# Moving a hybrid decoder's bulk transfers to SyncE and reordering the sample rows' steps

**Profile.** One profiled execution on the slowest core, in us unless ns is written; L12 is line 12 of the kernel. 1 busy time (PEld: TensorE's weight loads), 2 busy tenths in 40 slices (PEclk: granted clock), 3 DMA queues, 4 the chain that ended last, 5 costly groups with the idle time before them and its releaser, 6 DMA issues.

```text
span 951.3 us, 23907 instructions; the slowest of 8 cores (929.9 to 951.3 us)
## 1 busy us (share of the span) xinstructions
PE 777.1 (82%) x8246; PEld 524.6 (55%) x8246; DVE 587.9 (62%) x1157; ACT 490.7 (52%) x927; POOL 272.4 (29%) x380
## 2 busy tenths in 40 slices
PE   1686499869899867888979699999899888989584
PEld 1454266545657545565746458575667456565431
DVE  5874837418566644847656275748576585867554
ACT  4373555326446443645544365747557465655443
POOL 8201213202122514543122113122122464541220
PEclk9897679979989898998989799999999889899877
DMA  8992272943407384265669653041404355341212
GB/s 186 180 233 75 34 162 41 121 134 72 147 18 195 68 207 120 70 183 127 196 180 155 193 171 107 7 149 24 145 19 135 68 157 132 113 111 43 74 20 91
DMA packets 113285, 110.90 MB, mean 117 GB/s; under 512 B 78512, under 2 KB 87616, under 8 KB 112416
## 3 DMA queue, kind: packets, MB, share of 16 engines
q0 software_dynamic: 10128, 33.28, 19.4%
q10 hardware_dynamic: 16768, 54.83, 17.0%
q1 hardware_dynamic: 86272, 21.27, 10.4%
HBM read 96.57 MB, written 38.77 MB: 142 GB/s over the span
## 4 chain that ended last, share of the span: by engine, by line
PE 50%; DVE 14%; DMA 14%; issue 10%; ACT 5%; POOL 3%; SPq 2%; ACTq 1%; DVEq 1%; POOLq 0%
PE P_bank L382 37%; PE Q_bank L382 12%; DMA y<-xo 5%; DMA scr_g<-g 3%; DVE wout L784 2%; SPq L1130 2%; DMA SB<-scr_v 2%; DMA hgs<-SA 2%; DMA gF<-scr_g 2%; DVE mixT L1620 1%; POOL rs L1714 1%; DVE xo L1532 1%; ACT ga L1239 1%; DVE attG L1415 1%; ACT ga L1359 1%
## 5 line engine op out<-in xcount | busy, mean ns | idle before, releaser
L382 PE MATMUL P_bank<-hT,win 128*128 128x256 bf16 x2432 | 299.7, 281 | 26.5 <-ACT sz L1365 20.6
L382 PEld LDWEIGHTS P_bank<-hT,win 128*128 128x128 bf16 x2432 | 237.4, 100 | 69.9 <-issue 29.9
L382 PE MATMUL P_bank<-wout,mixT 128*128 128x512 bf16 x512 | 131.6, 419 | 8.1 <-DVE mixT L1428 5.4
L382 PE MATMUL P_bank<-win,hT 128*128 128x512 bf16 (+1 forms) x512 | 104.0, 356 | 1.0 <-ACT vtok L1351 1.0
L382 PEld LDWEIGHTS P_bank<-wout,mixT 128*128 128x128 bf16 x512 | 51.9, 105 | 80.5 <-issue 36.1
L1714 POOL TENSOR_TENSOR rs<-rs,sz 128x512 f32<-128x512 f32 x48 | 58.6, 1223 | 83.9 <-ACT rs L1338 79.6
L1620 DVE SCALAR_TENSOR_TENSOR mixT<-Q_bank,pp,rs 128x256 bf16<-128x256 f32 x96 | 41.5, 478 | 54.6 <-POOL rs L1714 54.4
L382 PEld LDWEIGHTS P_bank<-win,hT 128*128 128x128 bf16 x512 | 51.1, 104 | 38.1 <-issue 14.9
L1398 DVE TENSOR_TENSOR hT<-P_bank,pp 128x1024 bf16<-128x1024 bf16 x32 | 39.1, 1223 | 39.6 <-PE P_bank L434 39.4
L1658 POOL CAST SbH<-S 128x192 bf16<-128x192 f32 x48 | 17.9, 373 | 158.8 <-DVE S L1458 158.8
L1351 ACT ACTIVATE vtok<-P_bank 128x512 bf16<-128x512 f32 x48 | 28.5, 596 | 44.7 <-PE P_bank L382 34.3
(11 more groups left out here) (300 smaller groups left out, 1558.5 us busy)
## 6 DMA issues: line engine op xcount, KB each, us to landing
xo<-xp ACTq DMA_DIRECT2D x16, 512.0 KB, 6.4
y<-xo ACTq DMA_DIRECT2D x16, 512.0 KB, 7.0
xt<-y ACTq DMA_DIRECT2D x16, 512.0 KB, 5.6
xt<-xp ACTq DMA_DIRECT2D x14, 512.0 KB, 6.3
xo<-y ACTq DMA_DIRECT2D x14, 512.0 KB, 6.1
yp<-xo ACTq DMA_DIRECT2D x14, 512.0 KB, 3.1
win<-w_in POOLq DMA_DIRECT2D x9, 512.0 KB, 16.7
win<-wb_in ACTq DMA_DIRECT2D x9, 512.0 KB, 5.7
```

What stands on the lines that cost most here:

```text
L382: return pe.matmul(out, lhsT=lhsT, rhs=rhs, start=start, stop=stop, skip_group_check=True)
```

**Old kernel.**

| | us |
|---|---|
| median of the kernel's runs | 955.9 |
| lowest and highest run | 951.27, 1012.14 |
| profiled execution, its own time | 952.34 |
| its span, on core 6, the slowest | 951.3 |
| spans of the eight cores | 929.9 to 951.3 |
| TensorE busy (share of the span) | 777.1 (82%) |
| VectorE busy | 587.9 (62%) |
| ScalarE busy | 490.7 (52%) |
| GpSimd busy | 272.4 (29%) |
| mean granted TensorE clock, core 6 | 0.892 of full speed |
| moved by DMA | 110.90 MB, mean 117 GB/s |

**Reference program.**

```python
# two layers of: x + W_out(concat[HGRN2 group, GLA group, S5 group]) on rmsnorm(x)
def mixer_layer(x, s_hg, s_gla, s_re, s_im, ...):
    h = rmsnorm(x, norm_g)
    p = jnp.einsum('btd,de->bte', h, w_in).astype(f32)     # 1024 -> 25 units of 128 columns and rb
    qa, fa, ia, za, qb, kb, vb, zb, rb, uc, zc = jnp.split(p, _split_points(), axis=-1)
    ...
    o_a, s_hg_new = gated_recurrence(q_a, k_a, ia, log_f, s_hg)
    o_a = head_rmsnorm(o_a, hg_norm_g).reshape(bsz, t, A_WIDTH) * jax.nn.silu(za)
    o_b, s_gla_new = gated_recurrence(qb * B_DK ** -0.5, kb, vb, log_g, s_gla)
    o_b = head_rmsnorm(o_b, gla_norm_g).reshape(bsz, t, B_WIDTH) * jax.nn.silu(zb)
    y_c, s_re_new, s_im_new = s5_ssm(uc, A, B, C, D, log_dt, s_re, s_im)
    y_c = jax.nn.gelu(y_c)
    y_c = y_c * jax.nn.sigmoid(y_c @ w_glu + b_glu)
    o_c = y_c * jax.nn.silu(zc)
    mix = jnp.concatenate([o_a, o_b, o_c], axis=-1)
    return x + jnp.einsum('bte,ed->btd', mix, w_out), s_hg_new, s_gla_new, s_re_new, s_im_new
# x_prompt (8, 2048, 1024) and x_sample (128, 1, 1024) both go through the two layers
# and through a last rmsnorm; every recurrent state is an output too
```

**Modification.** The loads of `xt` and `xo` and the stores of `y0` and `yp` are issued by SyncE (SP) instead of ScalarE, at other places of the order. The casts of the layer-1 `w_in` move from iterations 2 to 5 (groups 0 and 1 in iteration 2) to the start (groups 0 and 1) and iterations 2 to 4; the layer-1 `w_out` is no longer cast to `wb_out` in iteration 8 and copied by SP, but cast straight into SBUF in iteration 9. The sample rows' GELU is run by ScalarE before its switch to the tables of Ln and Exp, with VectorE's steps around it moved to match. GpSimd's transfers of the samples' inputs (`pool_s_move`) go behind the S5 additions and carries of the block, and the transfers of the samples' GELU and of their first state go ahead of `pool_rz`. `dve_yfin` moves behind the second `dve_mix`.

```diff
--- before.py
+++ after.py
@@ -143,7 +143,6 @@
         scr_gs = dscr("scr_gs", [2, 8, 16, 16], BF16)
         wb_in = dscr("wb_in", [25, 128, 1024], BF16)
         wb_rb = dscr("wb_rb", [128, 128], BF16)
-        wb_out = dscr("wb_out", [128, 8192], BF16)
         tb_B = dscr("tb_B", [128, 4096], BF16)
         tb_C = dscr("tb_C", [128, 2304], BF16)
         tb_C2 = dscr("tb_C2", [128, 2048], BF16)
@@ -244,7 +243,7 @@
 
 
         names = ["kload", "prm0", "prm1", "big0", "big1", "kf", "tmag", "tsin", "trot", "kcopy", "w2load", "wgload", "gfload", "tab", "out_r", "out_C", "out_C2", "out_B", "out_T", "tabinB", "tabinC", "tT_in", "tzero",
-                 "w0_rb", "w1_rb", "w0_out", "w1_out", "wcast", "wocast", "x_in0", "x_in1", "xo_in0", "xo_in1", "y_out0", "y_out1", "state_out",
+                 "w0_rb", "w1_rb", "w0_out", "w1_out", "wcast", "x_in0", "x_in1", "xo_in0", "xo_in1", "y_out0", "y_out1", "state_out",
                  "xsq", "xln", "xstat", "xs_rdy", "u_wr", "u_rd", "g_wr", "g_rd",
                  "lnf", "gsp1", "gsp2", "e1h", "e2h", "ega", "hscan", "gscan", "qt_rdy", "kt_rdy",
                  "dcp", "s_st", "s_bf", "s_zero", 
@@ -1030,6 +1029,14 @@
         def begin_wgl():
             pool.dma_start(out=wgl[:, :, :, :].rearrange("p l k c -> p l (k c)"), in_=w_gl.rearrange("l p k -> p l k")).then_inc(sm["wgload"], 16)
 
+        def pool_weights(k):
+
+            if k == 0:
+                pool.dma_start(out=wb_rb, in_=w_rb[1]).then_inc(sm["wcast"], 16)
+            for a in (5 * k, 5 * k + 3):
+                e = a + 3 if a == 5 * k else a + 2
+                pool.dma_start(out=wb_in[a:e], in_=w_in[1, a:e]).then_inc(sm["wcast"], 16)
+
         def tables_rot():
 
             tr = sm["trot"]
@@ -1051,6 +1058,8 @@
                 pool.tensor_scalar(out=ANG[l], in0=ANG[l], scalar1=math.pi, scalar2=-math.pi, op0=ALU.min, op1=ALU.max).then_inc(tr, 1)
             begin_w(WGROUPS[3:])
             begin_wgl()
+            pool_weights(0)
+            pool_weights(1)
             for l in (1, 0):
                 act.wait_ge(tr, 10)
                 act.activation(out=ROT[l][:, 544:1088], in_=ANG[l], func=AF.Sin).then_inc(sm["tsin"], 1)
@@ -1077,38 +1086,38 @@
                 pool.dma_start(out=wout[:, 2 * j:2 * j + 2, :], in_=w_out[0][:, 2 * j:2 * j + 2, :]).then_inc(sm["w0_out"], 16)
             pool.dma_start(out=gfr[:, :], in_=gfin.partition_broadcast(128)).then_inc(sm["gfload"], 16)
 
-        def act_xload(x):
+        def sp_xload(x):
             src = xp if x < 8 else y0
             r = (x % 8) * 256
             for t in range(2):
                 if x > 0:
-                    act.wait_ge(sm["xs_rdy"], 2 * (x - 1) + t + 1)
+                    sp.wait_ge(sm["xs_rdy"], 2 * (x - 1) + t + 1)
                 if x >= 8:
-                    act.wait_ge(sm["y_out%d" % t], 16 * (x - 7))
-                act.dma_start(out=xt[:, t, :], in_=src[r + t * 128:r + (t + 1) * 128, :]).then_inc(sm["x_in%d" % t], 16)
-
-        def act_xo(o):
+                    sp.wait_ge(sm["y_out%d" % t], 16 * (x - 7))
+                sp.dma_start(out=xt[:, t, :], in_=src[r + t * 128:r + (t + 1) * 128, :]).then_inc(sm["x_in%d" % t], 16)
+
+        def sp_xo(o):
             src = xp if o < 8 else y0
             r = (o % 8) * 256
             for t in range(2):
                 if o > 0:
-                    act.wait_ge(sm["y_out%d" % t], 16 * o)
+                    sp.wait_ge(sm["y_out%d" % t], 16 * o)
                 else:
-                    act.wait_ge(sm["tT_in"], 16 * 16)
-                act.dma_start(out=xo[:, t, :], in_=src[r + t * 128:r + (t + 1) * 128, :]).then_inc(sm["xo_in%d" % t], 16)
-
-        def act_y1(o, t):
+                    sp.wait_ge(sm["tT_in"], 16 * 16)
+                sp.dma_start(out=xo[:, t, :], in_=src[r + t * 128:r + (t + 1) * 128, :]).then_inc(sm["xo_in%d" % t], 16)
+
+        def sp_y1(o, t):
             dst = y0 if o < 8 else yp
             r = (o % 8) * 256
             if o < 8:
-                act.wait_ge(*P.emptied("out%d1" % t, o))
+                sp.wait_ge(*P.emptied("out%d1" % t, o))
             else:
-                act.wait_ge(sm["y_fin"], 2 * (o - 8) + t + 1)
-            act.dma_start(out=dst[r + t * 128:r + (t + 1) * 128, :], in_=res(o)[:, t, :]).then_inc(sm["y_out%d" % t], 16)
-
-        def act_y(o):
+                sp.wait_ge(sm["y_fin"], 2 * (o - 8) + t + 1)
+            sp.dma_start(out=dst[r + t * 128:r + (t + 1) * 128, :], in_=res(o)[:, t, :]).then_inc(sm["y_out%d" % t], 16)
+
+        def sp_y(o):
             for t in range(2):
-                act_y1(o, t)
+                sp_y1(o, t)
 
         def sp_u(b):
             if b >= 2:
@@ -1134,13 +1143,6 @@
                 sp.wait_ge(sm["glu_m"], a)
             sp.dma_start(out=gF[:, :, :], in_=scr_g[a % 2].rearrange("k g c j n -> (g c) k (j n)")).then_inc(sm["g_rd"], 16)
 
-        def sp_wout():
-            sp.wait_ge(*P.filled("out11", 7))
-            sp.wait_ge(sm["wocast"], 16 * 2)
-            for j in range(4):
-                sp.dma_start(out=wout[:, 2 * j:2 * j + 2, :].rearrange("p u c -> p (u c)"),
-                             in_=wb_out[:, j * 2048:(j + 1) * 2048]).then_inc(sm["w1_out"], 16)
-
         def sp_tables_B():
             for n in ("r", "C", "C2", "B", "T"):
                 sp.wait_ge(sm["out_" + n], 16)
@@ -1165,17 +1167,10 @@
             sp.wait_ge(sm["xfin"], 4 * (l + 1))
             sp.dma_start(out=s5p[l], in_=zca[:, 5, :]).then_inc(sm["state_out"], 16)
 
-        def pool_weights(k):
-
-            if k == 0:
-                pool.dma_start(out=wb_rb, in_=w_rb[1]).then_inc(sm["wcast"], 16)
-            if k < 5:
-                for a in (5 * k, 5 * k + 3):
-                    e = a + 3 if a == 5 * k else a + 2
-                    pool.dma_start(out=wb_in[a:e], in_=w_in[1, a:e]).then_inc(sm["wcast"], 16)
-            else:
-                pool.dma_start(out=wb_out[:, 0:4096], in_=w_out[1][:, 0:4, :].rearrange("p u c -> p (u c)")).then_inc(sm["wocast"], 16)
-                pool.dma_start(out=wb_out[:, 4096:8192], in_=w_out[1][:, 4:8, :].rearrange("p u c -> p (u c)")).then_inc(sm["wocast"], 16)
+        def pool_wout1():
+            pool.wait_ge(*P.filled("out11", 7))
+            for j in range(4):
+                pool.dma_start(out=wout[:, 2 * j:2 * j + 2, :], in_=w_out[1][:, 2 * j:2 * j + 2, :]).then_inc(sm["w1_out"], 16)
 
 
         def act_x(x):
@@ -1805,23 +1800,27 @@
             dve.wait_ge(sm["a_k"], 3 * l + 1)
             dve.tensor_scalar(out=sv[:, 48:96], in0=sv[:, 0:48], scalar1=-1.0, scalar2=1.0, op0=ALU.mult, op1=ALU.add
                               ).then_inc(sm["a_k"], 1)
+
+        def dve_s_x0(l):
+            x1 = sm["a_x1"]
             dve.wait_ge(sm["a_x0"], 16 * (l + 1))
             dve.tensor_copy(out=SB[:, 512:640].bitcast(BF16), in_=SA[:, 0:256]).then_inc(sm["a_x0b"], 1)
-
-        def dve_s_s5(l):
-            x1 = sm["a_x1"]
             dve.tensor_tensor(out=s3(SA[:, 512:768]), in0=s3(SA[:, 0:256]), in1=pf(cca[:, l, 0:16], 16), op=ALU.mult).then_inc(x1, 1)
             dve.tensor_tensor(out=s3(SA[:, 768:1024]), in0=s3(SA[:, 256:512]), in1=pf(cca[:, l, 16:32], 16), op=ALU.mult).then_inc(x1, 1)
             dve.wait_ge(x1, 3 * l + 2)
             dve.tensor_tensor(out=SA[:, 512:768], in0=SA[:, 512:768], in1=SA[:, 768:1024], op=ALU.add).then_inc(x1, 1)
+
+        def dve_s_s5(l):
             dve.wait_ge(*Q.filled("s_V", l))
-            dve.wait_ge(x1, 3 * l + 3)
+            dve.wait_ge(sm["a_x1"], 3 * l + 3)
             dve.tensor_tensor(out=SA[:, 512:768], in0=Q.bank("s_V", l)[:, 0:256], in1=SA[:, 512:768], op=ALU.add
                               ).then_inc(Q.done("s_V", l), 1)
             dve.wait_ge(*Q.filled("s_y", l))
             if l == 1:
                 dve.wait_ge(sm["a_g2"], 1)
             dve.tensor_copy(out=sy[:, 0:256], in_=Q.bank("s_y", l)[0:16, 0:256]).then_inc(Q.done("s_y", l), 1)
+
+        def dve_s_y(l):
             dve.wait_ge(*Q.emptied("s_y", l))
             dve.tensor_tensor(out=sy[:, 256:512], in0=sy[:, 0:256], in1=sy[:, 0:256], op=ALU.mult).then_inc(sm["a_y"], 1)
             dve.wait_ge(sm["a_y"], 2 * l + 1)
@@ -2003,7 +2002,7 @@
         pe.wait_ge(sm["kload"], 16)
         pe_hT(0, 0)
         pe_hT(0, 1)
-        act_xload(1)
+        sp_xload(1)
 
         for it in range(0, NB + 2):
             b, a, o, x = it, it - 1, it - 2, it + 1
@@ -2043,6 +2042,8 @@
                 act_tB(1)
             if S3 is not None:
                 act_s_gate(S3)
+            if S4 is not None:
+                act_s_gelu(S4)
             act.preload_act_table_set("natural_log_exp_and_others")
             if inb:
                 act_z(b)
@@ -2077,12 +2078,8 @@
             if o == NB - 1:
                 for t in range(2):
                     act_ystat_last(t)
-                for t in range(2):
-                    act_y1(o, t)
             elif 8 <= o < NB - 2:
                 act_ystat(o)
```

(63 more changed lines are left out.)

**Forecast.** TensorE, 82% busy, was taken to bound the kernel, so only its idle time could be won. The terms 20 + 10 + 3 - 8 = 25 us, off a level of 952 to 956, gave about 930 us, range 914 to 948.

**Effect.** New time over old: 0.9704, so faster.

The changed kernel's runs took 925.05, 925.35 and 929.01 us, against 951.27, 955.9 and 957.03 us before: a ratio of 0.9704, 95% interval 0.9642 to 0.9766, so 3.0% faster. (In some executions one die is granted a lower clock and the time is near 1,000 us, whatever the kernel; such runs are in no comparison here.) The profiled execution took 929.01 us, with spans of 907.5 to 928.0 us on the eight cores.

The account below looks back on a forecast made before the run.

Parts of the forecast that it names:

- Two stalls come from ScalarE: SiLU gates stand behind ScalarE's wait for the y0 store; with SP issuing, both TensorE stalls go, about 20 us.
- The samples' states lose their neighbour: GpSimd's gate product behind the samples' states: without a cast there, the 13.70 us store lands in 3.7, saving 10 us.
- The reordered sample steps: The new order of the samples' steps should give about 3 us.
- SP's longer stream, the casts at the start and the lower clock: Costs taken as 8 us: late stores delaying g's bounce, start casts sharing DMA engines with the tables, less clock.
- The clock: A busier TensorE is granted less than 0.80 to 0.94 seen around the stalls (mean 0.892); part of the 8 us.
- The strongest way to the other side: SP waits before bouncing g in 14 iterations; 2 us lost in each, 28 us, cancels the gain: about 962 us.

**Why the prediction was right, with three of its terms mis-sized.**

The forecast was 930 us, faster by over 2%; the runs took 925.05 to 929.01 us, 3.0% less than before (interval 2.3 to 3.6%). The main cause: in three passes of the main loop (iterations, counted from 0) TensorE stood idle for 13.2, 18.9 and 15.4 us on the slowest core, and now has 1.6, 5.3 and 1.8 us of idle time there. These iterations, 2, 5 and 8, are 14.0, 11.7 and 15.7 us shorter, 41.4 us in all. Behind all three were bulk casts of weights that ran beside another transfer on which an in-order engine was waiting.

The size came out partly by luck. Between the two profiled executions, 58.1 us were won where the prediction had 33, and 35.8 us given back where it had 8; the two errors, 25.1 and 27.8 us, nearly cancel, and the spans differ by 23.3 us where the forecast had 25.

- Two stalls come from ScalarE, which waits for the store of y0 before it issues a reload, and both go because SyncE issues these: 20 us. The stalls went, and the two iterations (2 and 8) are 29.6 us shorter. The cause was named only half. With the transfers alone moved to SyncE, a store in iteration 2 still took 26.5 us to land beside the casts, and yet TensorE's idle time there fell from 13.2 to 4.4 us, and in iteration 8 from 15.4 to 2.1. With the casts alone moved, ScalarE still issuing, the idle time fell to 2.5 and 5.7 us. Either part takes most of both stalls away; a stall needed the slow transfer and an engine held by it. The 20 us were TensorE's waits for the gates alone. Of the 29.6 us, 25.1 are idle time, other waits in the same iterations among it, and 4.5 are busy time at a higher clock: 0.87 rose to 0.94 and 0.93. The stall of iteration 8 was largest on the slowest core: over the eight cores its idle time was 8.9 us on average before, 2.3 with the transfers alone moved and 4.6 with the casts alone moved.
- The samples' states lose their neighbour, saving 10 us: iteration 5 lost 11.7 us, and with the casts alone changed it lost 11.9. The samples' slowest store fell from 13.70 to 3.8 us (first line before, second after; smallest, median and largest time to landing). This step was right in cause and size, and it belongs in the main to the casts: with only the transfers moved that iteration stayed at 65.7 us, and with only the samples' order changed it lasted 61.7.

```profile
DMA to landing us min/median/max: 3.0/3.7/13.7
DMA to landing us min/median/max: 3.0/3.2/3.8
```

- The reordered sample steps give about 3 us. This term was too small, and it left out a cost. In the changed kernel iterations 3, 11, 13 and 14 are together 16.8 us shorter, and with the samples' old order put back three of them (3, 11, 13) rose by 15.3 us. But iteration 4 is 9.9 us longer, because the bounce of the samples' GELU through HBM, 15.84 us beside the casts, now stands ahead of the gate products on GpSimd's stream; with the old order put back iteration 4 fell to 45.7 us. In the kernel before, the order alone gave 0.6% (0.2 to 1.1%), 5.9 us of 952.7.
- SP's longer stream, the casts at the start and the lower clock cost 8 us. This was the step that was sized worst. Iteration 0 alone grew by 19.2 us. The mechanism was named, the casts sharing the DMA engines with the tables, but no time was read for it: the store of a table, tb_B, landed after 39.34 us instead of 14.2, and the DMA engines had already been busy for 0.85 of that iteration. With the w_in casts put back at their earlier places the same store took 10.9 us and the iteration 60.4, so the early casts are the cause.
- The clock was in the same 8 us. It did not fall over the whole: the median of the eight cores' means rose from 0.892 to 0.899. In single iterations it did. On the slowest core iterations 6 and 7, with the same matmuls, were granted 0.88 and 0.87 instead of 0.97 and 0.93, and 6.3 us of busy time came back there.

The early casts are still not a plain loss. With the w_in casts put back, iteration 0 was 21 us shorter on the slowest core and the kernel no faster (0.9763, 0.9682 to 0.9845, against 0.9704, 0.9642 to 0.9766). In the means over the eight cores, 16.1 us were saved in iteration 0 and 11.1 us lost in iteration 5, where a cast ran beside the samples' states again; 5.5 us more went in iteration 2. On the slowest core and one other the clock took a share too: TensorE's busy time in iterations 1 to 3 was 13.3 us longer on the slowest, at granted clocks of 0.67 and 0.76 in iterations 1 and 2 where the changed kernel had 0.76 and 0.94. The other six cores do not show this (140.6 to 143.2 us busy in iterations 1 to 3, against 139.1 to 143.1).

That the store is as slow on SyncE's queue as on ScalarE's beside the casts (26.5 and 25.09 us) agrees with the Trainium skill, "DMA: Bandwidth & Descriptors", section "Issuing engines are not separate DMA queues", by which transfers started by different engines run on the same 16 DMA engines and interleave. What moving them buys is only whose instruction stream is held.

The strongest way to the other side, SP held between the outputs and the bounce of g, the GLU's input, did not come about: TensorE's waits for that input (gF) fell from 9.8 to 5.1 us, though SP now carries 67.41 MB on its queue instead of 21.27. Its price was also summed wrongly: by the prediction's own terms, a level of 954 less 33 won, plus 28 for SP and 8 for the clock and the rest, is 957 us and not 962.

How the 3.0% divide is settled only roughly: each part alone (transfers, casts, samples' order) gave 1.7, 1.0 and 0.6%, 3.3% in sum, which is within the interval of the whole. Taking one part out cost 0.6 to 1.2%, with overlapping intervals; of the casts only those of w_in were taken out, so the w_out casts were not tried by themselves.

**What to carry to other kernels.**

In this kernel a slow transfer cost little until an in-order engine with other work waited for it, so look at both sides of such a wait: moving the casts away and moving the wait to an engine whose other work did not suffer by it each removed most of the same two stalls, and only the third (11.7 us) needed the casts to go. Before bulk work is moved to an "empty" stretch, read the DMA share of that stretch: at 0.85 it was nearly full, and the table store behind it went from 14.2 to 39.34 us. And when a bounce through HBM is put ahead of a step that TensorE needs, price it at its time beside whatever runs there (15.84 us), not at its median (2.6 us). Last, read more than the slowest core before a cause is named: a loss of 13.3 us to the clock on that core was on two of the eight, and what all eight shared was another iteration, 11.1 us longer.

**What the runs showed of the hardware that was not expected.**

The granted clock of the same work differs between the cores of one execution. With the w_in casts put back, cores 0 and 6 ran nearly the same matmuls about their iterations 1 and 2, at these clocks (the last number but two; core 0 first):

```profile
88.00:150.00 62.00, 46.81 (x451) 31.58 (x450) 33.73 (x66) 31.54 (x60) 13.14 (x21) 0.69 0.41 68
150.00:211.00 61.00, 59.09 (x651) 38.88 (x649) 31.65 (x66) 27.02 (x50) 12.36 (x20) 0.78 0.67 125
```

```profile
88.00:150.00 62.00, 47.65 (x485) 32.97 (x484) 35.53 (x71) 33.26 (x63) 13.85 (x22) 0.77 0.40 69
150.00:211.00 61.00, 53.57 (x661) 37.19 (x660) 31.66 (x67) 26.80 (x50) 14.06 (x23) 0.89 0.72 128
```

These are means between the engine's two levels of 2.4 and 1.2 GHz. Cores 0 and 1 were granted 0.78 and 0.76 in iteration 2 and took 58.4 and 59.8 us of busy time for it; the other six were granted 0.88 to 0.91 and took 51.8 to 53.8 us, and in the changed kernel all eight had 0.94 and took 51 to 52 us. What TensorE did in iteration 0 does not set the two cores apart: it lasted 62.6 and 60.4 us on them and 60.8 to 61.9 on the six, with 19.9 and 19.8 us of idle time against 20.7 to 23.7. On cores 0 and 1 the clock was already low in iteration 1 (0.69 and 0.67, against 0.76 to 0.79). The cause is open.

SP's issue of a DMA can itself stand still. The loads of U, each of 16 KB, took a median of 0.649 us to issue at the start of the changed kernel, and 8.01 us at most (duration in ns, smallest, median and largest; then the times to landing):

```profile
L1131 SPq DMA_DIRECT2D U<-scr_u x8: 336/649/8010, 35.1 to 46.9; - x8
DMA to landing us min/median/max: 10.7/19.8/46.9
```

In the kernel before, and with the w_in casts put back, neither of which has casts at the start:

```profile
L1122 SPq DMA_DIRECT2D U<-scr_u x16: 325/448/4269, 37.8 to 94.9; - x16
DMA to landing us min/median/max: 1.7/6.9/19.3
L1129 SPq DMA_DIRECT2D U<-scr_u x16: 329/446/7362, 37.8 to 94.3; - x16
DMA to landing us min/median/max: 1.7/6.5/19.7
```

So the slow issue, up to 7.36 us there, does not need the early casts; the DMA engines were busy for 0.85 to 0.87 of iteration 0 in all three kernels. The longest time to landing, 46.9 us against 19.3 and 19.7, comes with them.
